# Order of the partitions in the copied conv rows: shift, phase, channel becomes phase, channel, shift

**Profiler page.** The page is one execution under the profiler, slowest core; times in us unless marked ns, Lnnn a source line. Parts: engine busy times, 40 slices in busy tenths (PEclk is TensorE's granted clock), DMA queues, the critical chain, the costliest instruction groups (busy, mean ns, idle before and its releaser), DMA issues.

```text
span 1654.8 us, 26123 instructions; the slowest of 8 cores (1629.2 to 1654.8 us)
## 1 busy us (share of the span) xinstructions
PE 1464.7 (89%) x8107; PEld 692.2 (42%) x8194; DVE 791.9 (48%) x1758; ACT 546.2 (33%) x964; POOL 270.5 (16%) x363
## 2 busy tenths in 40 slices
PE   3937699986999869999989988999989989999996
PEld 1423354432444324444444433444444434444442
DVE  3546338513385224843556433754447534752523
ACT  3445352413533124331442224431542224421111
POOL 1142041111510114001140013200140013200000
PEclk9977899997999979999999999999999999999998
DMA  9856687877977667458854896449864696546641
GB/s 191 188 170 159 157 191 172 186 170 157 264 212 214 174 172 242 136 168 215 232 158 141 194 179 230 144 156 216 215 204 132 199 176 198 166 143 189 203 159 71
DMA packets 137687, 299.66 MB, mean 181 GB/s; under 512 B 58176, under 2 KB 68800, under 8 KB 137552
## 3 DMA queue, kind: packets, MB, share of 16 engines
q1 hardware_dynamic: 65328, 199.92, 38.7%
q0 software_dynamic: 33696, 88.63, 25.2%
q10 hardware_dynamic: 38528, 9.44, 4.1%
HBM read 280.41 MB, written 46.40 MB: 197 GB/s over the span
## 4 chain that ended last, share of the span: by engine, by line
PE 61%; DMA 23%; issue 6%; DVE 4%; ACT 3%; POOL 2%; DVEq 0%; POOLq 0%; ACTq 0%; SPq 0%
PE ps L670 45%; PE ps L1282 11%; DMA vsc<-vT 11%; DMA wring<-wpack 4%; DMA wring<-wsc 3%; DMA out<-h 3%; DMA rep<-vsc 3%; ACT yT L628 1%; DVE h L1315 1%; DMA gfin<-norm_final_g 1%; PE ps L649 1%; PE ps L871 1%; DVE xn_tm L616 0%; ACT yT L1306 0%; PE ps L1191 0%
## 5 line engine op out<-in xcount | busy, mean ns | idle before, releaser
L670 PE MATMUL ps<-x2T,wring 128*128 128x512 bf16 x2816 | 654.9, 387 | 41.3 <-DMA wring<-wsc 22.3
L670 PEld LDWEIGHTS ps<-x2T,wring 128*128 128x128 bf16 x2816 | 276.0, 99 | 380.1 <-issue 74.5
L1282 PE MATMUL ps<-wring,actT 128*128 128x512 bf16 x1368 | 313.2, 386 | 29.8 <-DMA wring<-wpack 27.7
L1266 DVE SCALAR_TENSOR_TENSOR ftmp<-ftmp,ps 128x512 f32<-128x512 f32 x176 | 120.7, 686 | 278.8 <-ACT ftmp L1265 267.0
L1265 ACT ACTIVATE ftmp<-ps 128x512 f32<-128x512 f32 x176 | 105.4, 599 | 361.5 <-PE ps L670 343.5
L1282 PEld LDWEIGHTS ps<-wring,actT 128*128 128x128 bf16 x1408 | 138.2, 99 | 200.5 <-issue 44.5
L670 PE MATMUL ps<-xT,wring 128*128 128x512 bf16 x736 | 168.6, 385 | 4.3 <-ACT xT L654 3.4
L1268 DVE SCALAR_TENSOR_TENSOR actT<-ftmp,ps 128x512 bf16<-128x512 f32 x176 | 120.0, 685 | 64.8 <-PE ps L670 60.4
L670 PE MATMUL ps<-wring,yT 128*128 128x512 bf16 x489 | 120.1, 388 | 11.6 <-DMA yT<-rep 5.7
L670 PE MATMUL ps<-wring,xT 128*128 128x512 bf16 x488 | 113.7, 381 | 2.5 <-issue 1.0
L670 PEld LDWEIGHTS ps<-xT,wring 128*128 128x128 bf16 x736 | 72.3, 99 | 92.1 <-issue 11.9
(11 more groups left out here) (179 smaller groups left out, 1224.1 us busy)
## 6 DMA issues: line engine op xcount, KB each, us to landing
wring<-wsc SPq DMA_DIRECT2D x303, 512.0 KB, 4.9
wring<-wpack POOLq DMA_DIRECT2D x79, 512.0 KB, 9.4
wsc<-wring SPq DMA_DIRECT2D x48, 512.0 KB, 7.4
h<-xin POOLq DMA_DIRECT2D x28, 512.0 KB, 9.7
out<-h POOLq DMA_DIRECT2D x28, 512.0 KB, 9.4
rep<-vsc POOLq DMA_DIRECT2D x24, 543.0 KB, 16.0
rep<-vsc SPq DMA_DIRECT2D x8, 543.0 KB
yT<-rep SPq DMA_DIRECT2D x64, 64.0 KB, 3.3
```

Source lines behind the costliest of these rows:

```text
L670: ins = e.matmul(pt_ap, lhsT=lhs(kc), rhs=rhs(kc), start=(kc == 0), stop=(kc == KC - 1))
L1266: P.add("dve", lambda e: e.scalar_tensor_tensor(out=th[:], in0=th[:], scalar=1.0, in1=pg[:], op0=ALU.add, op1=ALU.mult), R=[Bpg, Bth], W=[ ...
L1282: ins = e.matmul(ps[t][:], lhsT=actT[:, j, t * 128:(t + 1) * 128], rhs=wd3[:, j - j0, :], start=(j == 0), stop=(j == NJ - 1))
```

**Timings so far.**

| what | value |
|---|---|
| time, median of 3 runs | 1654.49 us (1651.18 to 1657.85) |
| profiled execution, its own time | 1656.39 us |
| its span on the slowest core (core 4) | 1654.8 us (all cores 1629.2 to 1654.8) |
| PE busy | 1464.7 us, 89% |
| DVE, ACT, POOL busy | 791.9, 546.2, 270.5 us |
| DMA, mean over the span | 299.66 MB, 181 GB/s |
| chain of waits: PE, DMA, issue | 61%, 23%, 6% |
| of it `vsc<-vT`, `rep<-vsc` | 11%, 3% |

**Computes.**

```python
u = rms_norm(h, norm_mix_g[l]) @ w_in[l]
c_val, c_gate, q, k, v, g, gate_lr = jnp.split(u, split_idx, axis=-1)
y_conv = conv_group(c_val, c_gate, ...)
#   v = u_val * sigmoid(u_gate)
#   y = depthwise causal conv of v, width 31, + conv_b
#   y = silu(LayerNorm(y))
y_gla = gla_group(q, k, v, g, gate_lr, ...)     # gated linear attention
h = h + jnp.concatenate([y_conv, y_gla], axis=-1) @ w_out[l]
h = h + swiglu(rms_norm(h, norm_ffn_g[l]), w_ffn_gate[l], w_ffn_up[l], w_ffn_down[l])
y = rms_norm(h, norm_final_g)
```

**Change tried.** The 128 partitions of `rep` are filled in another order. Before, partition = shift, then phase and channel; after, partition = phase and channel, then shift. The same 128 rows are read, from the same addresses; the access pattern's two outer dimensions change places. The weights of the conv are permuted on the host in the same way, and the pattern that spreads them (`id16`, built once) is a sum over other partitions.

```diff
 def build_par():
-    for n_, dst in ((16, id16[:]), (2, par2)):
-        P.add("dve", lambda e, n_=n_, dst=dst: e.tensor_reduce(
-            out=dst, in_=identf[:].rearrange("p (k a) -> p a k", a=n_), axis=AX.X, op=ALU.add), R=[Bid, Bact[9]], W=[Bpar])
+    for dst, src, ax in ((id16[:], identf[:].rearrange("p (k a b) -> p a k b", a=16, b=4), AX.XY),
+                         (par2, identf[:].rearrange("p (k a) -> p a k", a=2), AX.X)):
+        P.add("dve", lambda e, dst=dst, src=src, ax=ax: e.tensor_reduce(
+            out=dst, in_=src, axis=ax, op=ALU.add), R=[Bid, Bact[9]], W=[Bpar])
...
 rows = src[k].rearrange("a q n -> (a q) n")[:, 1:1 + n]
-rows = bass.AP(tensor=rows.tensor, offset=rows.offset, ap=[[1, 4], [8 * (16 + HT), 32], [1, n]])
+rows = bass.AP(tensor=rows.tensor, offset=rows.offset, ap=[[8 * (16 + HT), 32], [1, 4], [1, n]])
...
-conv_w4 = np.zeros((4, 2, 16, 4, 8, 4, 2), np.float32)
+conv_w4 = np.zeros((2, 16, 4, 4, 8, 4, 2), np.float32)
...
-                    conv_w4[3 - i, ph, :, :, :, w, a] = cw[8 * w + 2 * i + 1 - ph + a].transpose(1, 0, 2)
+                    conv_w4[ph, :, 3 - i, :, :, w, a] = cw[8 * w + 2 * i + 1 - ph + a].transpose(1, 0, 2)
```

**Estimate beforehand.** TensorE sets the time where the change acts and stops there for DMA. Of 71.3 us of waits, two thirds (47 us) plus a few us for clock were taken off: 1654 - 51 = 1603 us, range 1572 to 1632.

**After the run.** The kernel now needs 5.5% less time.

The changed kernel takes 1568.04 us (median) beside 1656.17 us for the kernel before on the same chip. The ratio is 0.9451, 95% interval 0.9392 to 0.9511: 88 us less. The slowest core's span went from 1654.8 to 1566.0 us (now core 3), and all cores lie between 1550.4 and 1566.0 us. TensorE's matmuls come in the same order as before.

What follows compares the result with a forecast made beforehand.

Steps and rivals of the forecast that it cites:

- The mechanism: Conv-row reads: four outer steps keep about four of sixteen DMA engines working; with 32, all sixteen share a read.
- The landing: Conv-row read of 543 KB at the busy slices' 200 GB/s: about 3 us, not 16.
- two thirds of 71.3 us of waits for DMA: TensorE waits: packed weights 27.7 + 11.8 us, stored 22.3, conv rows 9.5; two thirds caused by these reads, 47 us.
- the clock term: TensorE matmuls after a shorter stop run at the granted full clock: a few us more gained.
- What the forecast saw of GpSimd: The write no longer stands behind four loaded engines, so GpSimd issues the weight loads behind it sooner; no separate size.
- The hot spot that the forecast saw for SyncE's loads: Loads through SyncE meet the same four loaded DMA engines and lose that hot spot after the change; no separate size.
- The way to slower: Sixteen-engine reads stand before every weight load: half a microsecond at each of 32 reads, 1670 us; chance of slower 0.03.

**Why the prediction was right in direction and too small.**

**The mechanism.** The forecast was that four outer steps (the size of the outermost dimension of the read's access pattern) put a read of 543 KB on four of the sixteen DMA engines and that 32 steps spread it. That is the main cause of the measured outcome, 88 us less. With four outer steps put back into the changed kernel, the shift left innermost, it took 1662.81 us, as long as the kernel before (ratio 1.0019, 0.9972 to 1.0067); with the old order of the partitions kept and the read cut into four reads of 32 outer steps each, it took 1576.24 us (ratio 0.9496). The steps move the time; the order of the rows moves it by 8 us at most, which the intervals don't tell from nothing. The Trainium skill, "DMA: Bandwidth & Descriptors", section "Why a DMA increments its semaphore by 16 and not by 1", says that the engines are the largest number up to 16 that divides the outermost dimensions of both patterns, and that on a hardware queue only the engines used post an end. The trace agrees: 96 more 4-byte packets for SyncE's 8 reads, 12 each.

**The landing.** The forecast put a spread read at about 3 us, from the 200 GB/s of busy slices. It took 8.0 us in the median. On core 4 it was 9.0 in the stretch of blocks 2 and 3, where the DMA engines were busy for a share of 0.91, and 6.8 in the blocks behind, at 0.64; that the reads share the engines with the weight loads fits this, but no run took the loads away. The read still came off TensorE's path.

**The sum, where it failed.** The forecast took two thirds of 71.3 us of waits for DMA, 47 us, and "a few us more" for the clock: 51 us, with a range that ended at 82. Measured were 88. The failed steps are the clock term, which was far too small, and the waits with no DMA at their end, which were put at nothing. On core 4, whose span fell by 99.3 us, the parts can be read:

- The forecast's waits fell from 71.3 to 16.0 us: 55.3, where 47 were counted, so two thirds was a little low. With the waits for transposes, which it left out, all of TensorE's waits for DMA fell from 77.0 to 24.3 us: 52.7.
- Busy time of the same matmuls fell from 1464.7 to 1437.2 us: 27.5 us, where some 4 were counted. This was the largest miss. TensorE runs at one of two levels, 1.2 or 2.4 GHz, and a mean below 1 is a mix of them. In the stretch of blocks 2 and 3 the mean granted clock rose from 0.92 to 0.99, while the idle time, 47.8 us before, fell to 13.1.
- The other idle time fell by 19.1 us (190.1 to 118.3 in all, less the 52.7). The forecast had nothing for it. Most of it is one chain that names no DMA at its end: the wait of TensorE for the LayerNorm sums, which GpSimd forms, fell from 15.3 to 1.5 us (10.9 to 15.3 before and 0.2 to 6.1 after over the eight cores).

What a wait costs in clock is seen in two pieces of the timeline, first before:

```profile
368.48 0.71 POOL L818 DMA_DIRECT2D rep<-vsc  x1 [14.20 <-DMA vsc<-vT]
369.89 3.57 PE L1282 MATMUL ps<-wring,actT 128*128 128x512 bf16 x8 [8.05 <-DMA wring<-wpack]
```

and the same kind of matmuls after (core 3):

```profile
369.19 1.89 PE L1283 MATMUL ps<-wring,actT 128*128 128x512 bf16 x8 [1.43 <-DMA wring<-wpack]
```

After a stop of 8.05 us eight matmuls took 3.57 us, after one of 1.43 us they took 1.89. Other long waits look alike: after 4.96 us in the kernel before, eight such matmuls took 3.57 us again. Over each of these two sets in the kernel before the granted clock was 0.50 (1.2 GHz), over the eight matmuls after the short stop 1.00 (2.4 GHz). This price doesn't stand in the line of the wait.

The chain through GpSimd, in block 5 of the kernel before (core 4):

```profile
994.42 1.42 POOL L818 DMA_DIRECT2D rep<-vsc  x2 [21.80 <-DMA vsc<-vT]
...
1010.66 0.53 POOL L1318 DMA_DIRECT2D out<-h  x1 [0.67 <-DVE dec L1101]
1011.95 0.53 POOL L1242 DMA_DIRECT2D h<-xin  x1 [0.76 <-DMA out<-h]
1018.52 0.53 POOL L1242 DMA_DIRECT2D h<-xin  x1 [6.04 <-DMA out<-h]
...
1027.41 0.72 POOL L922 TENSOR_TENSOR mtmp<-mtmp 128x256 f32<-128x256 f32 x1
1028.27 0.67 PE L923 MATMUL ps<-mtmp,par 128*128 128x256 f32 x2 [3.83 <-POOL mtmp L922]
```

GpSimd waits 21.80 us for a write behind a read, issues two reads at once, and its stores of `out` land behind those; it waits for the stores before it loads the next `xin`, and only then forms the sums for which TensorE waits 3.83 us. With reads on sixteen engines the stores land in 4.7 us and no longer in 9.4 (medians of the whole span). No run changed this chain alone.

**What the forecast saw of GpSimd.** It said that GpSimd would issue weight loads sooner, and gave this no part of its own. It is a large one: with the changed reads and GpSimd held some 8 us by small copies before each read in blocks 2 and 3 alone, the kernel took 1598.88 us, 30 of the gained 88 us lost again. In those blocks the packed weights had also landed more slowly before, in 14.1 us against 9.8; no run shows what that alone was worth. The 38.4 us of the third stretch, where no `wpack` loads are left, come by other ways. On core 4 the wait for stored weights fell there from 16.0 to 4.0 us, the one for the LayerNorm sums from 15.3 to nothing that is listed, and TensorE's busy time by 11.0. The hot spot that the forecast saw for SyncE's loads shows while a block's reads are in flight: stored weights issued then landed in 9.1 to 15.5 us before and in 5.7 to 9.6 after (medians of blocks 4 to 7). No run took these apart.

**The way to slower.** The feared cost, reads on all sixteen engines in front of every weight load, up to 1670 us, did not come: over the whole span weight loads land in 4.7 us through SyncE (4.9 before) and 9.7 through GpSimd (9.4 before). In the stretch of blocks 2 and 3 alone SyncE's loads did land later, in 8.6 us against 7.2, but TensorE's wait for them fell there too, from 6.2 to 3.6 us.

**What to carry to other kernels.**

Look at the outermost dimension of every DMA whose landing is long for its bytes: a 543 KB read with four outer steps took 16.0 us and made a 136 KB write behind it take 14.0; with 32 steps each took 8.0. When such a transfer shares an in-order issuer with weight loads, count the loads issued late behind it, and not only those that land slowly. When waits of TensorE are removed, add what the matmuls after them ran below full clock: here 27.5 us of busy time beside 71.8 us of idle time on one core.

**What the runs showed of the hardware that was not expected.**

In GpSimd's queue the counts fit an engine that carries none of a read's rows and still gets a 4-byte packet for each row of a busy one: 384 of them per read with four outer steps (24 reads, 33,696 packets against 24,480), and 128 per read with eight (27,552 packets, 3,072 more than with 32), that is 8 idle engines times 16 rows. They are not what makes the read slow: in the trace of the kernel before, a 4-byte packet of this queue took 9 ns in the median and a row of the read 249. SyncE's queue shows only the ends: with eight outer steps 65,360 packets, 4 more for each of 8 reads than with four. GpSimd also spent less time on a read's issue, 560 ns in place of 722, and 628 with eight outer steps. Eight outer steps, half of the engines by these counts, brought most of the gain (ratio 0.9526, 0.9451 with 32).
